# Eight-core hybrid encoder block: decay factors scaled on ScalarE, one wide query convolution, weight places opened at other times, and another order of the work

## The diff under test

The steps "g" of the delta rule multiply by `rho` on ScalarE for the chunks marked A in `G_BY`, and VectorE then does one product over four heads instead of four. The query convolution runs once over eight heads. `lanes` (a part of `ya`), `square` (`lane_n`) and `early_q` (`q_own`) are new places for weights, and `more_whi` opens four tiles sooner. Which engine takes the taps, one part of the first normalisation and of the triangular sums changes, and `INPUT` and `ORDER` are replaced.

```diff
-XHAT_BY = "ADDA"
-TAP_BY = "AAADDDAADAAAAAAA"
-TRI_BY = "DDADDDDDDD"
+XHAT_BY = "ADDD"
+TAP_BY = "DAADDDDDDAADAAAD"
+G_BY = "DADADADDDA"
+TRI_BY = "DDDDDDDDDD"
...
-MORE = {"h": 8, "kv": 2, "u": 1, "kdec": 1, "xd": 2, "att": 3, "work": 5, "whi": 1}
+MORE = {"h": 8, "kv": 2, "u": 1, "kdec": 1, "xd": 2, "att": 3, "work": 5, "whi": 1, "lanes": 1, "square": 1}
...
-        if b >= B_GQ:
-            cols.append(("qconv", b - B_GQ))
-        if b == B_GROUPS - 1:
-            cols += [("qsilu",), ("hs",)]
+    cols += [("qconv",), ("qsilu",), ("hs",)]
...
-ORDER = "m5 f m2 f3 m f m3 f m f2 m3 f m4 f2 m3 f2 ...
+ORDER = "m5 f m f4 m4 f m f2 m f3 m3 f m2 f2 m5 f2 ...
...
-                "early_att": (1, min(("values",), ("att", 0, 0), key=PLACE.get))}
+                "early_att": (1, min(("values",), ("att", 0, 0), key=PLACE.get)), "early_q": (1, ("qconv",))}
+
+CLOSINGS = {"lanes": ("att", 0, ATT_STEPS - 1), "square": ("grpend", GROUP_AT["f2", 0])}
...
-    frees = {("h", 0): ("kvhalf", NKV - 1, 1), ("whi", 0): ("kvhalf", NKV - 1, 1),
+    frees = {("h", 0): ("kvhalf", NKV - 1, 1), ("whi", 0): ("kvpart", NKV - RING, 3),
+             ("lanes", 0): ("scatter",), ("square", 0): ("scatter",),
...
-                    if name in ("h", "whi"):
-                        if not open_ & {("h", 0), ("whi", 0)}:
-                            wait_used(sp, B_KV + NKV - 1)
-                            ...
+                    if name == "whi":
+                        wait_used(sp, B_KV + NKV - RING)
+                    elif name in ("lanes", "square"):
+                        sp.wait_ge(scattered, 1)
+                    elif name == "h":
+                        wait_used(sp, B_KV + NKV - 1)
+                        ...
@@ ScalarE, the delta rule
+                elif kind == "g":
+                    if G_BY[2 * n + g] == "A":
+                        act.wait_ge(rho_ready[g], 1)
+                        ...
+                        for j in range(4):
+                            head = 4 * g + j
+                            part = products(n, g, c)[:, j, :]
+                            ins = nc.scalar.activation(part, part, ACT.Copy, scale=rho[:c, n, head:head + 1])
+                        ins.then_inc(u_scaled, 1)
@@ VectorE, the delta rule
+                    if G_BY[2 * n + g] == "A":
+                        dve.wait_ge(u_scaled, SCALED_RANK[n, g] + 1)
+                        take(tt(products_, bank4(key, c, c), products_, ALU.mult), *key)
+                    else:
+                        ...
@@ VectorE, the query convolution
-            def convolve_query(head):
-                ...
-                    if i == 0:
-                        ins = nc.vector.tensor_scalar(acc, src, tap, None, ALU.mult)
-                    else:
-                        ins = nc.vector.scalar_tensor_tensor(out=acc, in0=src, scalar=tap, in1=acc,
-                                                             op0=ALU.mult, op1=ALU.add)
+            def convolve_queries():
+                ...
+                for i in range(CONV_K):
+                    at = COL_QCONV + GH * i
+                    tap = col[:, at:at + GH].unsqueeze(2).to_broadcast([P, GH, OWN])
+                    src = q_cols[:, :, i + 1:i + 1 + OWN]
+                    if i == 0:
+                        tell(nc.vector.tensor_tensor(q_own[:], src, tap, ALU.mult), q_step, 1)
+                        continue
+                    tell(nc.vector.tensor_tensor(tmp, src, tap, ALU.mult), q_step, 2 * i)
+                    ins = nc.vector.tensor_tensor(q_own[:], q_own[:], tmp, ALU.add)
```

More of the change, by code:

```diff
@@ L134 @@
 BUSY_O, BUSY_Y, BUSY_MERGED, BUSY_MIX, BUSY_NORM = 0, 0, 0, 6, 8
-INPUT = "s0z4 s1 x0 t0z30 a01 x1 s2 t1 a00 a10 a11 h1 x2 t2z1 h0 a20z1 s4z1 l1 a21z4 m0z2 h2 w0 m1 l2 w1 x4z1 t4 a40 h4 l4 s3 l0 w2 p00 p01 x3 w3 t3 a31 a30 b0 p10 h3 l3 p11 c00 b1 C w4 c10 I"
+INPUT = "s0z2 x0 s1 t0z30 a01 x1 t1 a00 s2 a11 a10 x2z2 h0 h1 t2z1 a21z4 s4z1 a20z1 l1 m0z2 h2 w0 m1 l2z2 w1 x4z1 t4 a40 h4 l4 s3 l0 w2 x3 p00 w3 p01 t3 p10 a30 a31 c00 C h3 b0 p11 l3 I c10 b1 w4"
 INPUT_KINDS = {"s": "stats", "x": "xhat", "t": "turn", "a": "affine", "h": "hi", "l": "lo", "m": "metamix",
@@ L269, in late_steps @@
     return todo + [("mix", LN2), ("norm2", 0), ("norm2", 1)]
-ORDER = "m5 f m2 f3 m f m3 f m f2 m3 f m4 f2 m3 f2 m2 f2 m f2 m f3 m f m2 f m2 f m f2 m9 f m13 c m c2 m c m4 c3 m c m2 f i c m2 c5 m7 c f c2 m2 i c m3 f i2 f2 m i f i c m i m3 c m2 i c f i c i f m i m i f m i m i c2 m c2 m2 i c m c m c2 m i f2 i m c m c i c2 m i m4 c2 i f m c m2 i m c f m i c i m c2 i t f i m c2 m2 i m c f m3 t c4 i m f i3 f t m f m i c m c i m f m2 t c i c m i f c f2 c m i f m i m4 i c f3 i c t f3 m i f i f3 m i c f2 m f3 i c f2 m i f2 i m i t f t c f i f3 m i f2 m f m i f m f c i c f m i f c f i m f c m c f i m t i c f2 c f m c f i m f2 c i f m2 i c f t m f m f i m f c f m i f i f c m f2 t i2 c f m i f c2 f c f t i f m2 c t f3 c f c f2 c f i f3 c f3 t f i f t f2 i2 f t m2 t2 m2 t m t m2 t f m f m13 i f3 m i f2 m2 i f2 m8 f m3 f3 m f2 m f m f2 m4 f m f3 m f m f m f3 m2 f m f5 m2 f2 m f5 m f6 m f3 i m2 f2 m3 f m f8 m f2 m"
+ORDER = "m5 f m f4 m4 f m f2 m f3 m3 f m2 f2 m5 f2 m f2 m f3 m f3 m2 f3 m2 f2 m2 f m2 f2 m2 f m21 c m c m c m2 c2 m c m2 c f c i f2 c m2 c3 m5 c f m c m3 i m3 f i2 c f c m c i c i m i c m f m c m2 c m i2 c i m c i f m c i2 m i c m2 c m i m3 c3 m2 i2 c f m c i c3 m3 i m f m c2 m2 i f m c2 f c2 m i m2 c m i2 c t f i m i m i m c m f m f m c t m f i2 c2 m f c i f c m i m i m2 c m c t f2 c4 f i f c t i f i m4 f2 m2 i f i m f c i t f2 i3 f m i c i m2 i2 f2 c i f c f2 m2 f3 i t2 f2 m i m2 c f i c m f4 i m2 i f3 m f i c2 f c f c i f i m t c f i f c i m f c m i f c i f m3 f t f m i2 f m c2 f i f m f m f3 i t f c2 f m f3 c2 f t i f i f2 i m f m c2 f t c f c f2 i2 f3 i c f t f i t f4 t m2 t m t2 m3 f t m t f m2 i m11 f i m f3 m f2 m2 f m8 f2 m3 f m f2 m f3 m f2 m3 f2 m f m f3 m4 f m i f m f2 m f4 m f2 m f3 m f2 m f2 m f m f4 m f m f3 m f3 m2 f8 m"
 def plan():
@@ L308 @@
 ZWIDE = 224
+SCALED = [step[2:] for step in STEPS if step[:2] == ("delta", "g") and G_BY[2 * step[2] + step[3]] == "A"]
+SCALED_RANK = {chunk: rank for rank, chunk in enumerate(SCALED)}
 FIRST_TURN = next(step[1] for step in STEPS if step[0] == "turn")
@@ L380, in slots_of_blocks @@
     free = {start + i: (freed, start + i) for _, _, start, more, freed in REGIONS for i in range(more)}
-    ends = {start + i: PLACE[EARLY_PLACES[name][1]] for name, _, start, more, _ in REGIONS if name in EARLY_PLACES
+    closings = {name: step for name, (_, step) in EARLY_PLACES.items()} | CLOSINGS
+    ends = {start + i: PLACE[closings[name]] for name, _, start, more, _ in REGIONS if name in closings
             for i in range(more)}
@@ L394 @@
 EARLY = {name: max((DONE_RANK[b] for b in WANTED if start <= SLOT[b] < start + more), default=None)
-         for name, _, start, more, _ in REGIONS if name in EARLY_PLACES}
+         for name, _, start, more, _ in REGIONS if name in EARLY_PLACES or name in CLOSINGS}
 KV_START = {n: start for name, n, start, _, _ in REGIONS if name == "kv"}
+WORK_START = next(start for name, _, start, _, _ in REGIONS if name == "work")
+OTHERS = [start for name, _, start, _, _ in REGIONS if name in EARLY_PLACES and name not in ("early_k", "early_v")]
 HOME = {s: s for s in range(SLOTS)} | {RAW + i: KV_START[i % (NCH - 1) + 1] + i // (NCH - 1) for i in range(2 * (NCH - 1))}
+HOME |= {s: WORK_START + i for i, s in enumerate(OTHERS)}
+HOME |= {next(start for name, _, start, _, _ in REGIONS if name == "lanes"):
+         next(start for name, _, start, _, _ in REGIONS if name == "att")}
 LANDINGS = {b: sum(HOME[SLOT[a]] == HOME[SLOT[b]] for a in WANTED[:n + 1]) for n, b in enumerate(WANTED)}
@@ L646, in build @@
         raws = {"wst": wst, "h": more_h, "xd": more_xd, "att": more_att, "work": more_work}
-        for name, home in (("early_stage", "stage"), ("early_z", "zraw"), ("early_gates", "gate_b"), ("early_att", "sc")):
+        for name, home in (("early_stage", "stage"), ("early_z", "zraw"), ("early_gates", "gate_b"), ("early_att", "sc"), ("early_q", "q_own"),
+                           ("lanes", "ya"), ("square", "lane_n")):
             raws[name] = sb(name, [P, 1, D], place[home])
+        assert (SPLIT_RANK[B_KV + NKV - RING] + 3) % RING == 0
         over_whi = Region(place["whi"], place["hT"])
+        raws["whi"] = over_whi("more_whi", [P, MORE["whi"], D])
         rows_sb = over_whi("rows_sb", [P, NROWS - R_BOUT, GW])
-        raws["whi"] = over_whi("more_whi", [P, MORE["whi"], D])
         lows = {name: sb(f"low_{name}", [P, n, D], place["wst" if name == "wst" else f"more_{name}"], F32R)
@@ L720, in build @@
         q_step = sem("q_step")
+        rho_ready = [sem(f"rho_ready{g}") for g in range(2)]
+        u_scaled = sem("u_scaled")
         q_conv = sem("q_conv")
@@ L788, in ring @@
         def ring(b):
-            return SPLIT_RANK[b] % RING
+            return (SPLIT_RANK[b] + 3) % RING
         def packed(t):
@@ L962, in _ @@
```

(59 more changed lines are left out.)

## What the kernel has to compute

```python
h = _layernorm(h, ln_in_g, ln_in_b)
proj = h @ w_in + b_in                       # aq, ak, av, gq, gk, gv, gz, gb, ga, mga, mgb
ya = _sliding_window_sink_attention(aq, ak, av, sinks)
qkv = silu(causal_depthwise_conv(concat(gq, gk, gv), conv_w))     # CONV_K = 4, 8 heads of 128
# gated delta rule, per chunk of tokens and head
lmat = where(strict, einsum(kb, kc) * decay, 0)                   # kb = kc * beta
sol = triangular_solve(lmat + eye, [v * beta, kb * exp(g)])
o = recurrence over the chunks
merged = sigmoid(mga) * (ya @ w_branch_a) + sigmoid(mgb) * (yb @ w_branch_b)
h = _layernorm(ALPHA * h + merged @ w_out + b_out)
h = _layernorm(ALPHA * h + (silu(h @ w_gate) * (h @ w_up)) @ w_ffn_out)
return h[:, CHUNK:]
```

## Baseline

| | |
|---|---|
| time, median of 3 runs | 393.46 us |
| the profiled execution's own time | 394.28 us |
| span of its slowest core (core 6) | 392.4 us |
| spans of all cores | 388.3 to 392.4 us |
| mean granted TensorE clock, by core | 0.957 to 0.971 |
| busy in the span: TensorE, its weight load | 365.5 us (93%), 275.2 us (70%) |
| busy: VectorE, ScalarE, GpSimd | 208.8, 163.2, 26.2 us |
| moved by DMA | 84.16 MB |

### Profiler output for the unedited kernel

The page is one execution under the profiler, slowest core; times in us unless marked ns, Lnnn a source line. Parts: engine busy times, 40 slices in busy tenths (PEclk is TensorE's granted clock), DMA queues, the critical chain, the costliest instruction groups (busy, mean ns, idle before and its releaser), DMA issues.

```text
span 392.4 us, 7277 instructions; the slowest of 8 cores (388.3 to 392.4 us)
## 1 busy us (share of the span) xinstructions
PE 365.5 (93%) x2835; PEld 275.2 (70%) x2835; DVE 208.8 (53%) x458; ACT 163.2 (42%) x422; POOL 26.2 (7%) x34
## 2 busy tenths in 40 slices
PE   7759998999999989899999999999999999999862
PEld 7659998779999989797688686554645743336421
DVE  2986458646978899998635453454282310000003
ACT  3565588779476332333526185744101012111000
POOL 0113000141303000000000000020020000000000
PEclk9877999999999999989779999999999999999998
DMA  7960337213135343325899999888999999999981
GB/s 188 327 215 0 101 110 167 55 53 107 56 109 162 109 158 112 107 60 174 199 311 313 330 350 304 271 265 242 335 332 339 339 295 339 334 339 315 315 312 30
DMA packets 24481, 84.16 MB, mean 214 GB/s; under 512 B 2816, under 2 KB 3712, under 8 KB 24448
## 3 DMA queue, kind: packets, MB, share of 16 engines
q1 hardware_dynamic: 24288, 83.57, 67.4%
q10 hardware_dynamic: 160, 0.13, 0.1%
HBM read 83.42 MB, written 0.26 MB: 213 GB/s over the span
## 4 chain that ended last, share of the span: by engine, by line
PE 64%; DVE 18%; DMA 8%; ACT 5%; issue 3%; SPq 0%; DVEq 0%; ACTq 0%
PE ps L1069 24%; PE ps L989 12%; PE ps L1249 10%; DMA more_h<-in_wstream 5%; DVE cacc L1863 3%; DVE lane_x L2027 3%; DVE lane_tmp L2024 2%; PE ps L1228 2%; DVE lane_n L2015 2%; PE ps L1184 2%; DMA col<-in_cols 2%; PE ps L1082 2%; PE ps L1274 1%; PE ps L1034 1%; DMA wst<-in_wstream 1%
## 5 line engine op out<-in xcount | busy, mean ns | idle before, releaser
L989 PE MATMUL ps<-hT,whi 128*128 128x264 f32 x512 | 102.1, 298 | 0.0
L989 PEld LDWEIGHTS ps<-hT,whi 128*128 128x128 f32 x512 | 82.0, 195 | 1.1 <-issue 0.8
L989 PE MATMUL ps<-hT,low_wst 128*128 128x264 f32 x256 | 74.5, 291 | 0.0
L989 PEld LDWEIGHTS ps<-hT,low_wst 128*128 128x128 f32 x256 | 49.9, 195 | 0.0
L1863 DVE SCALAR_TENSOR_TENSOR cacc<-cbuf,col,cacc 128x528 f32<-128x528 f32 x48 | 37.7, 786 | 4.1 <-ACT cacc L1469 2.7
L1838 DVE TENSOR_TENSOR low_wst<-wst,whi 128x1024 fp32r<-128x1024 f32 x16 | 19.6, 1224 | 19.2 <-ACT whi L1398 19.0
L1579 ACT ACTIVATE stage<-ps 128x512 f32<-128x512 f32 (+1 forms) x13 | 7.1, 545 | 45.1 <-PE ps L1069 45.1
L2072 DVE TENSOR_TENSOR hid<-sgate,ps 128x256 f32<-128x256 f32 (+1 forms) x6 | 2.4, 399 | 42.8 <-ACT sgate L1595 42.8
L1462 ACT ACTIVATE cbuf<-ps,col 128x264 f32<-128x264 f32 x24 | 11.6, 483 | 24.4 <-PE ps L989 24.4
L1398 ACT ACTIVATE whi<-wst 128x1024 fp32r<-128x1024 f32 x17 | 17.8, 1055 | 1.0 <-DMA wst<-in_wstream 1.0
L1034 PE MATMUL ps<-tail,wst 128*128 128x68 f32 (+1 forms) x80 | 14.0, 313 | 2.5 <-DMA wst<-in_wstream 2.2
(11 more groups left out here) (342 smaller groups left out, 693.7 us busy)
## 6 DMA issues: line engine op xcount, KB each, us to landing
wst<-in_wstream SPq DMA_DIRECT2D x45, 512.0 KB, 7.6
more_h<-in_wstream SPq DMA_DIRECT2D x31, 512.0 KB, 11.9
more_kv<-in_wstream SPq DMA_DIRECT2D x22, 512.0 KB, 11.6
more_u<-in_wstream SPq DMA_DIRECT2D x11, 512.0 KB, 14.1
more_work<-in_wstream SPq DMA_DIRECT2D x10, 512.0 KB, 19.1
more_kdec<-in_wstream SPq DMA_DIRECT2D x8, 512.0 KB, 11.2
more_att<-in_wstream SPq DMA_DIRECT2D x6, 512.0 KB, 13.5
more_xd<-in_wstream SPq DMA_DIRECT2D x4, 512.0 KB, 13.5
```

Source lines behind the costliest of these rows:

```text
L989: mm = nc.tensor.matmul(dst, w, v[:, k, at:at + n], start=start and m == 0, stop=stop and m == 2)
```

## Timing with the edit

Change in run time: -0.9%.

The changed kernel takes 390.34 us against 393.58 us before (medians of 13 runs each); the ratio is 0.991, 95% interval 0.989 to 0.993, which is 3.5 us (393.58 x 0.009). Four of the changed kernel's runs, and some in the experiments, had one die at a lower clock and took longer; the ratios, and the times in the comparison on one chip further down, leave them out.

A forecast was written before the change was run, and what follows sets the result against it. The prediction took the weight stream to set the end, with open places and TensorE's progress moving it; 1.6 us (place) + 1 us (VectorE) + 1 us (clock) made 3.6 us off: 389.9 us, 384.5 to 394.5 us 8 times in 10.

The forecast's parts named there:

- The stream sets the end: Kernel end: last weight block lands 18.09 us after issue, only 1.11 us of matmuls follow; DMA engines full from 280 us.
- One place of the four counts, 1.6 us: Weight stream: of four new places only `square` stays open to the end, saving one 512 KB block, 1.57 us.
- VectorE frees the scatter 1 us earlier: VectorE before the scatter: cheaper products and query convolution, less five more first taps; some 1 us reaches the scatter.
- 2.6 us at best: Steps "g" on VectorE: four chunks lose four products of 0.321 us, gain one at twice that; 4 x 0.64 us off.
- The clock gives 1 us: TensorE from 190 to 200 us at 0.58, losing 4.2 us; another order may fill the gap ahead, 1 us off.
- the total of 3.6 us off: Whole kernel: 1.6 + 1 + 1 us off, giving 389.9 us.
- three terms: Whole kernel: one place 1.6 us, VectorE's scatter 1 us and the clock 1 us off.
- The way to the other side: Middle, TensorE full: new order adds a stretch at 0.58, 4.2 us on, giving 395.1 us; slower by over 0.3%: 0.13.

## Afterwards

### Why the prediction came out near the time, and which of its steps failed

The main cause of the 3.2 us between the medians is that the stream of weights ends earlier, 381.3 to 378.4 us, because the new order does filler products earlier (37 matmuls of them by 190 us instead of 16, four to a block). Their places come free earlier, and so 2.9 more blocks are in by 240 us (73.4 instead of 70.5) and 1.7 more by 280 us, from where on the DMA engines are full in both kernels: 1.7 x 1.57 us = 2.7 us. Before, each core's last matmuls waited for the last block, which came 7.7 us later than TensorE could have used it on core 6. Only the 2.9 us of the stream became time: TensorE now reaches the FFN 4 us later (314.0 to 318.0 us), and the FFN takes it 61.2 us even with every block at hand. The two limits, the stream's and TensorE's, now meet within 1.1 us on every core.

**The stream sets the end: it held.** The prediction read it from an 18.09 us DMA at the end of the chain and from DMA engines full from 280 us on. After the change a block that lands near 378 us and 1.11 us of matmuls still end the chain on six of eight cores, while on two, among them the slowest, TensorE runs to the end without a wait.

**One place of the four counts, 1.6 us: it failed.** It was argued that places open before the stream is full don't matter. The four places alone, in the kernel before, cut the time by 0.55% (ratio 0.9931 to 0.9958), 2.2 us; on another chip their trace has the last block in 3.7 us earlier (380.1 to 376.4 us) and 1.8 more blocks in by 240 us, with no filler product done earlier. The step failed on the earlier opening of the split weights' place: it was left out because it acts before the stream is full, but there a block costs nothing. That place gets its first block at 150.04 us instead of 190.49 us, while the kernel before has its DMA engines busy for a share of 0.42 up to 190 us, and so one block less is left for the full stretch. This is read from the list of transfers; no run opened that place alone. Of the other places, the one in `ya` (`lanes`) got no block in any trace. But in the changed kernel these places are no part of the gain that can be measured: without them it takes 0.9951 of the time before, with them 0.9938, with intervals that overlap. Their stream ends at 375.7 us there instead of 377.3, one profile against another, which is the 1.6 us of the prediction by luck; and TensorE isn't ready for it: on that chip the FFN's matmuls ran to the end without a wait on all six cores whose clock stayed up. The parts don't add: the places alone gave 0.55%, the rest alone 0.49%, all together 0.62% on the same chip as the latter (0.9% in the first measurement; the intervals overlap).

**VectorE frees the scatter 1 us earlier: it failed.** VectorE did work less, 141.4 us up to 190 us against 143.8 on core 6. The wide operation of the query convolution took 0.69 us, within the 0.6 to 0.77 us assumed. The product over four heads took 0.69 us at full width against the 0.64 us assumed, and the whole step saved 1.8 us (10.4 us before, 6.3 + 2.3 us after) where 2.6 us at best were counted. Yet the scatter came 2.3 us later (189.4 to 191.7 us), because it can't be read from the sum of VectorE's work. 1.6 us of it are there before the gather (the copy into lanes ahead of the substitution), which began at 135.9 instead of 134.3 us: up to it VectorE works 2.8 us less on core 6 (93.0 to 90.2 us), but waits for TensorE 8.7 us instead of 3.7 (medians of the eight cores). The other 0.7 us arise between gather and scatter: half of the old convolution (4.4 us) was done before the gather, and now the whole wide one (4.85 us) stands behind it, with two more operations of the other convolution.

The lateness ahead of the gather goes with TensorE's clock at the start. Over the 24 core traces of the changed kernel, with and without its places, the eleven cores with a granted clock of 0.74 in the first 40 us scatter at 191.6 us, the six with 0.83 at 189.8 us. Over the 16 of the kernel before the same two clocks give 188.8 us (three cores) and 189.1 us (five). That the waits follow from the clock is an inference; no run changed the start of the order alone. The shares don't explain the lateness: the old shares under the new order put the scatter later still, at 193.3 us against 190.8 us, and the new shares with the wide convolution under the old order put it at 195.7 us, 6.7 us later than the old ones.

**The clock gives 1 us: it failed.** The stretch from 190 to 200 us was at 0.58 on the slowest core before, but that core was the lowest of the eight: their median was 0.75, and it rose to 0.79, which is 0.4 us. Against that, the first 40 us stood at 0.74 on six of eight cores (0.79 or 0.83 before), and a new dip to 0.74 stands from 290 to 300 us, behind 4.42 us without a matmul. Up to the FFN the clock costs 15.4 us instead of 12.8 (median over the cores), and 13.7 instead of 12.8 on the chip where both kernels ran side by side.

**What the prediction didn't have: the order itself.** It put the order at 1 us of clock. The changed kernel without the four places shows it, with its shares and the wide convolution, at 0.49% (0.23% to 0.75%) by another way: 6 blocks more of filler used up by 190 us ((40 - 16) / 4), so places free earlier, and the stream in at 377.3 instead of 380.1 us. That the order is needed for it, and not the shares, shows in the old order with the new shares, the wide convolution and the places: 2.4% slower, with the last block in at 386.9 us. And with the old shares under the new order 30 of these matmuls are done by 190 us, still nearly twice the 16 of before. Whether the order alone, without the wide convolution, would do as much is open. The price is the gap behind the recurrence, where 4.42 us of filler are missing. So the total of 3.6 us off came near the measured 3.2 us by luck, from three terms of which none made the time in the way it was counted.

**The way to the other side** was one more stretch at 0.58 where TensorE is full. The new dip stands where TensorE had been full, but it costs 1.7 us of clock on seven of the cores and 3.4 us on core 0, on top of the wait, and the kernel came out faster. What did make the new order slower was elsewhere: on one chip the FFN ran with stretches at 0.81, and the changed kernel without its places took 1.0135 of the time before, although its stream was in at 377.4 us. The changed kernel itself was not run on that chip, so whether it keeps its gain there is open.

### What to carry to other kernels

A kernel that ends on a weight stream can be shortened by letting blocks in earlier, whether by more places or by using the old ones up sooner; but read how long the last stage takes without a wait, as that floor is what is left (here 61.2 us from the start of the FFN), and each microsecond by which TensorE arrives later raises the time at which it ends. Filler work moved forward is missing later: look for the stretch that it used to cover. An order and the shares of the engines found together are one thing, and half of such a pair can cost more than the pair gains (here the new shares and the wide convolution under the old order made the kernel 2.4% slower). Read a clock or a stretch on all cores and not on the slowest alone (here 0.58 on it, 0.75 as the median).

### What the hardware showed that was not expected

- A granted clock of 0.81, a level beside 1.2 and 2.4 GHz. On one chip it came in all four profiled kernels, mainly in the FFN, in stretches of 4 to 15 us with returns to 1.00 between them. Cores 0 and 1, 2 and 3, 4 and 5, 6 and 7 had theirs at the same times, within 0.2 us on each one's own time axis. Elsewhere the kernels ran on eight cores without it, but for one profile of the changed kernel: there cores 4 and 5 were held at 0.81 from 322 us to the last few microseconds, for 71 us, and took 397.0 and 397.9 us, while cores 6 and 7 of the same die stayed at 1.00 through the FFN and took 384.7 and 387.0 us (core 4):

```profile
325.00:375.00 50.00, 50.00 (x246) 20.04 (x244) 2.40 (x6) 5.97 (x12) 0.00 (x0) 0.81 0.98 325
```

The Trainium skill, "TensorE: Matmul & The Clock Gate", section "Seeing it yourself", tells of a peak-current limit at 13/16 of the clock that takes a whole die once three of its cores run dense matmuls, and holds while the load lasts. The level agrees (13/16 = 0.81). The rest differs here: it took pairs of cores, in most profiles it took none with all eight at work, and where it took all of them it came and went.
- A lower clock in the FFN costs a kernel that waits for the stream there little, and one whose TensorE sets the end a lot. On that chip the kernel before took 392.6 us, within its 391.5 to 393.6 us elsewhere, while the changed kernel without its places took 397.56 us against 389.84 us where the clock stayed up. That the kernel before was spared because it waits for the stream is argued, as no trace of it was taken there.
- From 280 to 300 us the rows show 332 to 338 GB/s a core, with the DMA engines at a share of 1.00 and all eight cores drawing; the changed kernel with the old order moved 318 GB/s there. The Trainium skill, "DMA: Bandwidth & Descriptors", section "Specifications", gives about 358 GB/s as the share of a core in its memory; the 332 to 338 GB/s stay 6 to 7% under it.
